# Norms of the first recurrence: four heads' sums side by side, spread by row groups, and the queries' norm folded into the output's

## What was changed

The sums of four heads go into one bank, each on its own 32 partitions: `four_sums` multiplies by 32 columns of ones instead of 128. For the keys, ScalarE takes logarithm and exponential once for four heads, and `spread` brings the result of each group of 32 partitions to 128 partitions by a matmul that contracts over these 32 rows with a matrix whose first row is ones; the result stays in PSUM, where VectorE reads it. The queries aren't normalised any more: their sums, times EPS * 128 * 128 with EPS added first, are kept in a spare tile (both groups of four in one bank, in alternate halves of each 32 partitions) and are added to the sums of the output's squares in place of its EPS. The output's norm uses the same two steps, and its second spread comes one `z` projection later.

```diff
 CONST_128 = [..., "strict64",
-             "incl64"]
+             "incl64", "half_sums", "first_of32", "middle_of32"]
+    m["half_sums"] = (c >= 16) & (c < 32)
+    m["first_of32"] = j % 32 == 0
+    m["middle_of32"] = j % 32 == 16
...
+            def four_sums(out, sel, tiles, squared, n0, start=True, stop=True):
+                for q in range(HALF):
+                    pe.wait_ge(squared, n0 + q + 1)
+                    ins = mm(out[32 * q:32 * q + 32, :], sel, tile(tiles[q]), start=start, stop=stop)
+                return ins
+            def spread(name, g, src, sel, banks=ALL_BANKS):
+                for q in range(HALF):
+                    b = slice(32 * q, 32 * q + 32)
+                    begin(name, HALF * g + q, banks)
+                    end(mm(pst(name, HALF * g + q), const(sel)[b, :], src[b, :], start=True, stop=True))
...
                 project("qkv", h_mix, 4, i0=12)
-                unit_sums(0)
+                key_sums(0)
                 project("abkr", h_mix, 1)
+                key_spread(0)
                 project("qkv", h_mix, 1, i0=0)
                 narrow_turn("ab", ("abkr", 0), tile(V0 + 7), 16)
-                unit_sums(1)
+                key_sums(1)
                 project("qkv", h_mix, 1, i0=1)
+                key_spread(1)
...
                 project("qkv", h_mix, 1, i0=16, banks=(0,))
-                unit_sums(2)
+                query_sums(0)
                 project("qkv", h_mix, 1, i0=17, banks=(3,))
-                unit_sums(3)
+                query_sums(1)
...
                 project("z", h_mix, 1, banks=(3,))
-                for h in range(H):
-                    column_sums("onorm", h, [tile(24 + h % 4)], [(sem("onorm_sq"), h + 1)], banks=(6, 7, 0, 2, 1, 4, 5))
-                project("z", h_mix, 4, i0=1)
+                output_sums(0)
+                project("z", h_mix, 1, i0=1, banks=(0,))
+                output_sums(1)
+                output_spread(0)
+                project("z", h_mix, 1, i0=2, banks=(6,))
+                output_spread(1)
+                project("z", h_mix, 2, i0=3)
...
# ScalarE
-                def unit_rstds(g): ...     # 4 logarithms, 4 exponentials, for 4 groups of 4 heads
+                def key_rstds(g):          # 2 groups
+                    filled(act, "l2", g)
+                    link(af(tile(28 + g), pst("l2", g), ACT.Ln, bias=col("eps")), *read("l2", g))
+                    link(af(tile(28 + g), tile(28 + g), ACT.Exp, scale=-0.5), sem("l2_rstd"), g + 1)
...
-                act.wait_ge(sem("qk_normed"), 16)
                 act.wait_ge(sem("unit_rows"), 2)
...
-                    rstds("onorm", range(4 * g, 4 * g + 4), (28, 29, 30, 31), 1.0 / P, sem("o_rstd"), sem("o_scaled"))
+                    emptied(act, "onorm", g)
+                    link(af(tile(28 + g), tile(28 + g), ACT.Ln, scale=1.0 / P))
+                    link(af(tile(28 + g), tile(28 + g), ACT.Exp, scale=-0.5), sem("o_rstd"), g + 1)
...
# VectorE
-                        link(tt(tile(Q0 + i), tile(Q0 + i), tile(28 + n % 4), ALU.mult), sem("qk_normed"), n + 1)
+                        link(tt(tile(Q0 + i), tile(Q0 + i), pst("l2_unit", n), ALU.mult), *read("l2_unit", n))
...
+                filled(dve, "l2_query")
+                link(ts(tile(EXTRA), pst("l2_query"), EPS, EPS * P * P, ALU.add, ALU.mult), *read("l2_query"))
...
+                for g in range(2):
+                    filled(dve, "onorm", g)
+                    link(tt(tile(28 + g), pst("onorm", g), tile(EXTRA), ALU.add), *read("onorm", g))
                 for h in range(H):
-                    link(stt(tile(V0 + h), tile(V0 + h), col("dn_norm"), tile(28 + h % 4), ALU.mult, ALU.mult), sem("o_scaled"), h + 1)
+                    link(stt(tile(V0 + h), tile(V0 + h), col("dn_norm"), pst("onorm_unit", h), ALU.mult, ALU.mult), *read("onorm_unit", h))
...
# GpSimd: the queries' heads are no longer multiplied
-                    link(tt(x, x, tile(28 + n % 4), ALU.mult), sem("qk_normed"), n + 1)
```

More of the change, by code:

```diff
@@ L35 @@
 SLOTS = 3
-DUE_AT = {("z", 1): (("p5", 2, 1), 0), ("z", 2): ("onorm", 7), ("ai", 1): ("gmean", 0)}
+DUE_AT = {("z", 1): (("p5", 2, 1), 0), ("z", 2): ("onorm", 1), ("ai", 1): ("gmean", 0)}
 ADA_BASE = (8, 16, 34, 42, 8, 32, 40, 32, 40, 32, 40, 32)
@@ L141 @@
 ALL_BANKS, CHAIN_BANKS, DENSE_BANKS = tuple(range(8)), tuple(range(6)), (6, 7)
-STEP_BANKS, OUT_BANKS, SUM_BANKS = (0, 1, 2, 3), (4, 5), (1, 2, 4, 5)
+STEP_BANKS, OUT_BANKS = (0, 1, 2, 3), (4, 5)
 RM_BANKS = ((1, 2), (3, 4), (7, 0), (1, 2))
@@ L539, in column_sums, with half_sums @@
                 end(ins)
+            def half_sums(second):
+                return const("half_sums")[:, 0:32] if second else const("half_sums")[:, 16:48]
+            def four_sums(out, sel, tiles, squared, n0, start=True, stop=True):
[8 more added lines that the diff above has]
+                    end(mm(pst(name, HALF * g + q), const(sel)[b, :], src[b, :], start=True, stop=True))
             def halves(qt):
@@ L667, in block_1, with key_sums, key_spread, query_sums @@
                 pe.wait_ge(consts_in, 16)
-                def unit_sums(g):
-                    for n in range(4 * g, 4 * g + 4):
-                        column_sums("l2", n, [tile(24 + n % 4)], [(sem("l2_sq"), n + 1)], banks=ALL_BANKS if g < 2 else SUM_BANKS)
+                def key_sums(g):
+                    begin("l2", g)
+                    end(four_sums(pst("l2", g), const("ones")[:, 0:32], (24, 25, 26, 27), sem("l2_sq"), HALF * g))
+                def key_spread(g):
+                    pe.wait_ge(sem("l2_rstd"), g + 1)
+                    spread("l2_unit", g, tile(28 + g), "first_of32")
+                def query_sums(g):
+                    if g == 0:
+                        begin("l2_query", 0, (1,))
+                    end(four_sums(pst("l2_query"), half_sums(g), (24, 25, 26, 27), sem("l2_sq"), H + HALF * g, start=(g == 0), stop=(g == 1)),
+                        ("l2_query", 0), g)
+                def output_sums(g):
+                    begin("onorm", g, (6, 7))
+                    end(four_sums(pst("onorm", g), half_sums(g), (24, 25, 26, 27), sem("onorm_sq"), HALF * g))
+                def output_spread(g):
+                    pe.wait_ge(sem("o_rstd"), g + 1)
+                    spread("onorm_unit", g, tile(28 + g), "middle_of32" if g else "first_of32", banks=(1, 2, 4, 5))
                 def head_products(what, t, hf, banks):
@@ L710, in block_1 @@
                     for hf in range(2):
-                        pe.wait_ge(sem("qk_normed"), 4 * hf + 4)
+                        if t == 0:
+                            for h in range(HALF * hf, HALF * hf + HALF):
+                                emptied(pe, "l2_unit", h)
                         head_products("kk", t, hf, ALL_BANKS)
@@ L797, in block_1 @@
                 dense(8)
-                pe.wait_ge(sem("qk_normed"), 16)
+                pe.wait_ge(sem("conv_silu"), 16)
                 for t in range(NT):
@@ L1582, in conv_tap @@
                     link(nc.scalar.mul(tile(Q0 + i), pst("qkv", i), col("conv", 4 * i + 3)), sem("conv_tap"), n - 10)
[L1584 to L1587, removed]
+                def key_rstds(g):
+                    filled(act, "l2", g)
+                    link(af(tile(28 + g), pst("l2", g), ACT.Ln, bias=col("eps")), *read("l2", g))
+                    link(af(tile(28 + g), tile(28 + g), ACT.Exp, scale=-0.5), sem("l2_rstd"), g + 1)
                 for n in range(8):
                     conv_silu(n)
-                unit_rstds(0)
+                logarithm_next()
+                key_rstds(0)
                 filled(act, "abkr")
@@ L1601, in block_1 @@
                 link(af(sm4[:, AB_B, :, :], sm4[:, AB_E, :, :], ACT.Ln, bias=col("one")), sem("ab_act"), 1)
-                rstds("l2", range(4, 8), (28, 29, 30, 31), 1.0, sem("l2_rstd"), sem("qk_normed"))
+                key_rstds(1)
                 conv_silu(9)
@@ L1626, in block_1 @@
                 conv_silu(15)
-                unit_rstds(2)
                 conv_silu(16)
@@ L1631, in block_1 @@
                 conv_tap(18)
-                unit_rstds(3)
                 conv_silu(18)
@@ L1693, in block_1 @@
                     filled(act, "mq", i)
-                    if i == 0:
-                        act.wait_ge(sem("o_scaled"), 8)
                     if i == 8:
@@ L2221, in unit_heads @@
                         i = QKV_ORDER[n]
-                        dve.wait_ge(sem("l2_rstd"), n + 1)
-                        link(tt(tile(Q0 + i), tile(Q0 + i), tile(28 + n % 4), ALU.mult), sem("qk_normed"), n + 1)
+                        filled(dve, "l2_unit", n)
+                        link(tt(tile(Q0 + i), tile(Q0 + i), pst("l2_unit", n), ALU.mult), *read("l2_unit", n))
                 def conv(n):
@@ L2345, in block_1 @@
                             link(v.tensor_copy(spare(ST + hf), heads4(("su", t, hf))), *read(("su", t, hf)))
+                for g in range(2):
```

(14 more changed lines are left out.)

## The computation

```python
qkv = jax.nn.silu(causal_dwconv(jnp.concatenate([dn_q, dn_k, dn_v], axis=-1), dn_conv_w[l]))
q_a = l2_norm(qkv[..., :DN_QK].reshape(B, S, DN_HEADS, DN_DK))         # x * rsqrt(sum(x*x) + EPS)
k_a = l2_norm(qkv[..., DN_QK:2 * DN_QK].reshape(B, S, DN_HEADS, DN_DK))
...
o_a = gated_delta_rule(q_a, k_a, v_a, g_a, beta_a)   # chunks of 64; linear in q, which is scaled by dk ** -0.5
o_a = rms_norm(o_a, dn_norm_w[l]) * jax.nn.silu(dn_z.reshape(B, S, DN_HEADS, DN_DV))
y_a = o_a.reshape(B, S, DN_V) @ w_out_dn[l]
```

## The kernel as it stood

| | us |
|---|---|
| median of 3 runs (1995.37 to 1996.31) | 1995.6 |
| profiled execution | 1995.78 |
| its span | 1994.0 |
| TensorE matmul busy | 1947.0 (98%) |
| VectorE, ScalarE, GpSimd busy | 906.6, 822.7, 973.0 |
| `column_sums` with tiles and constants (L537), 120 records, busy | 54.7 |

### Profiler output for the unedited kernel

One profiled execution on the slowest core, in us unless ns is written; L12 is line 12 of the kernel. 1 busy time (PEld: TensorE's weight loads), 2 busy tenths in 40 slices (PEclk: granted clock), 3 DMA queues, 4 the chain that ended last, 5 costly groups with the idle time before them and its releaser, 6 DMA issues.

```text
span 1994.0 us, 26299 instructions
## 1 busy us (share of the span) xinstructions
PE 1947.0 (98%) x10206; PEld 1579.3 (79%) x10206; DVE 906.6 (45%) x1475; ACT 822.7 (41%) x1095; POOL 973.0 (49%) x754
## 2 busy tenths in 40 slices
PE   6999999999999999999999999999999999999997
PEld 3787888867788878888888779878877888888886
DVE  2678659965431332222102985469955521111101
ACT  4568342366552333232223755243346643232321
POOL 3647335643144555655655670043542556655662
PEclk9999999999999999999999999999999999999999
DMA  7312045431122422323233320034321322223222
GB/s 291 106 64 77 31 175 211 177 102 43 43 78 91 148 70 100 106 85 106 86 110 132 123 67 23 12 111 106 106 85 43 127 88 103 101 89 106 101 93 82
DMA packets 30828, 199.41 MB, mean 100 GB/s; under 512 B 5488, under 2 KB 7664, under 8 KB 9712
## 3 DMA queue, kind: packets, MB, share of 16 engines
q1 hardware_dynamic: 30704, 197.72, 28.4%
HBM read 188.79 MB, written 4.19 MB: 97 GB/s over the span
## 4 chain that ended last, share of the span: by engine, by line
PE 90%; DVE 3%; POOL 2%; ACT 2%; DMA 1%; issue 1%; SPq 0%; DVEq 0%; POOLq 0%; ACTq 0%
PE ps L461 24%; PE ps L463 23%; PE ps L462 23%; PE ps L537 2%; PE ps L479 1%; PE ps L480 1%; POOL WL L2746 1%; PE ps L937 1%; PE ps L924 1%; PE ps L567 1%; PE ps L502 1%; PE ps L677 1%; DMA ar<-ada_dram 1%; DVE ar L2094 1%; PE ps L929 1%
## 5 line engine op out<-in xcount | busy, mean ns | idle before, releaser
L2746 POOL TENSOR_TENSOR WL<-raw,WH 128x512 fp32r<-128x512 f32 x588 | 786.0, 1337 | 840.6 <-ACT WH L1426 797.8
L461 PE MATMUL ps<-hH,WH 128*128 128x512 f32 x1560 | 618.5, 396 | 2.6 <-ACT ar L1490 1.6
L463 PE MATMUL ps<-hH,WL 128*128 128x512 f32 x1560 | 607.7, 390 | 0.0
L462 PE MATMUL ps<-arR,WH 128*128 128x512 f32 x1352 | 526.0, 389 | 0.0
L1426 ACT CAST WH<-raw 128x2048 fp32r<-128x2048 f32 x147 | 280.8, 1911 | 471.0 <-DMA raw<-panels_dram 469.6
L461 PEld LDWEIGHTS ps<-hH,WH 128*128 128x128 f32 x1560 | 292.8, 188 | 74.8 <-issue 11.8
L463 PEld LDWEIGHTS ps<-hH,WL 128*128 128x128 f32 x1560 | 292.8, 188 | 62.1
L462 PE MATMUL ps<-xL,WH 128*128 128x512 f32 x792 | 308.8, 390 | 0.0
L462 PEld LDWEIGHTS ps<-arR,WH 128*128 128x128 f32 x1352 | 253.8, 188 | 53.2 <-issue 0.5
L461 PE MATMUL ps<-arR,WH 128*128 128x512 f32 x584 | 228.0, 390 | 0.0
L463 PE MATMUL ps<-arR,WL 128*128 128x512 f32 x584 | 227.2, 389 | 0.0
(11 more groups left out here) (401 smaller groups left out, 2319.4 us busy)
## 6 DMA issues: line engine op xcount, KB each, us to landing
raw<-panels_dram SPq DMA_DIRECT2D x145, 1024.0 KB, 4.9
ar<-ada_dram SPq DMA_DIRECT2D x12, 2048.0 KB, 12.1
xT<-xT_dram SPq DMA_DIRECT2D x2, 2048.0 KB, 9.0
out_dram<-xT SPq DMA_DIRECT2D x8, 512.0 KB, 2.8
ar<-ar SPq DMA_DIRECT2D x12, 256.0 KB, 7.2
xT<-out_dram SPq DMA_DIRECT2D x1, 2048.0 KB, 9.3
wide<-wide_dram SPq DMA_DIRECT2D x1, 1024.0 KB, 5.9
ar<-ar SPq DMA_DIRECT2D x8, 128.0 KB, 4.5
```

The costliest lines, as they stand in the source:

```text
L461: mm(out, lhs[0], rhs[0], start=first, stop=False)
L462: mm(out, lhs[0], rhs[1], start=False, stop=False)
L463: return mm(out, lhs[1], rhs[0], start=False, stop=final)
L2746: ins = tt(WL[:, n % SLOTS, c], raw[:, n % SLOTS, c], WH[:, n % SLOTS, c].bitcast(F32), ALU.subtract)
```

## Forecast, written ahead of the run

TensorE, 98% busy, was taken to bound the kernel: 11.5 us of matmuls saved, plus 1.6 us of an old wait, less 3.6 us for running into other engines, gives 9.5 us off and 1986 us, range 1981.5 to 1993.

## Timing with the edit

Run time stayed within half a per cent, up by 0.32%.

The changed kernel takes 2002.1 us (median of seven runs, 2001.2 to 2003.6) against 1995.6 us: a ratio of 1.0032, 95% interval 1.0023 to 1.0042. It is slower by 0.3%, where 0.5% faster was forecast. The runs of the changed kernel spread over 2.4 us, those of the kernel before over 0.9 us; beside the later runs the kernel before took 1995.4 and 1995.3 us (medians of 18 and 21 runs, 1994.4 to 2001.0).

A forecast was written before the change was run, and what follows sets the result against it.

The forecast's parts named there:

- ten rounds: Norms after the change: six rounds of four sums and four of four spreads, each 0.95 us if overlapping, 9.5 us together.
- the 24 sums: Norms before the change: 24 full fp32 matmuls on TensorE at 0.88 us each, 21 us in all.
- a case with two: Evidence for row groups overlapping: eight passes over 256 columns took 1.14 us, against 1.76 us one after another.
- strongest way to the other side: At the spreads: four row groups run one after another, 16 spreads cost 14 us, new round trips add waits; 2001 us.
- I take 3 to 4 us off: Loss where TensorE runs into other engines, at the inverse's joins and around 300 to 320 us; 3.6 us in the sum.
- a wait of 2.7 us: TensorE's wait for VectorE before the change, which the forecast placed at the joins of the inverse.
- the joins of the inverse: TensorE gets there some 8 us earlier, but VectorE, 18.5 of 20 us busy ahead of them, hardly gets quicker.
- The wait of 1.6 us on ScalarE's logarithms: TensorE's wait before the change; should mostly go, since two logarithms stand for eight; 1.6 us gained.
- VectorE is 19.3 of 20 us busy: Around 300 to 320 us, VectorE's start on its work hangs on the new, later spread; part of the 3.6 us.

## Looking back

### Why the prediction was wrong

**The main cause.** TensorE has less to do, but it was not the only engine near its limit around the norms. Where its shorter work no longer covered what the others were doing, it waited for them, 14.3 us from 80 to 320 us instead of 5.9, and in four stretches there it worked at half clock, 13.3 us in all, which costs 6.7 us. These two, 15.1 us, are more than the 8.2 us that the fewer matmuls save in these stages, and so the changed kernel falls back 6.9 us between the keys' first sums and the first modulation. Two runs bear on it. Kept busy with matmuls of no use in its four waits, the changed kernel took 1996.1 us instead of 2002.1, and about 4 us of that show in the three stages whose clock stayed up (1.0, 1.5 and 1.55 us). With the waits of the output's norm gone, by another bank for the fourth z projection and half of VectorE's products for the modulation left out, it took 1994.35 us. That the waits for the keys and the queries cost what the trace shows was not shown by a run without them.

**The price of the rounds was nearly right.** The forecast put ten rounds at 9.5 us and the 24 sums at 21 us. Measured are 1.00 us for four sums side by side and 1.07 us for four spreads, 10.3 us in all, against 20.6 us. Of this saving, for which the forecast had 11.5 us, 8.2 us are left in the stages, mostly since the second round for the queries did not run as one. The row groups, for which only a case with two had been seen, overlap four at a time: its strongest way to the other side, that they run one after another, did not happen, so the time it gave, 2001 us, is close to the measured one by chance.

**The step that failed** is "I take 3 to 4 us off": what TensorE would lose by running into other engines. The forecast was 11.5 us of matmuls, plus 1.6 us of an old wait, less 3.6 us for this. Measured up to the first modulation are 8.2 us, plus 2.6 us of old waits gone, less 17.7 us: 11.0 us of new waits (5.8, 2.3, 1.8 and 1.1) and 6.7 us of slow clock. It failed at three points.

First, the clock had no term at all. The trace of before shows 1.00 through these stages, even around a wait of 2.7 us. After the change, the same wait of 2.7 us is followed by a stretch at 1.2 GHz. The granted clock also fell with waits of 2.3 and 5.8 us, and 2.9 us behind one of 1.8 us.

Second, the places. The forecast had TensorE at the joins of the inverse 8 us earlier, to wait there for VectorE, and took a wait of 2.7 us in the kernel before as a sign of it. That wait isn't at the joins: it stands 24 us behind the first of them, at the products of the queries with the keys. And TensorE reached the first join 2.2 us later than before, at 198.3 us, so this limit was not met. The new waits came at the keys' second spread (ScalarE's exponential), at the queries' second sum (GpSimd's squares) and at the fourth z projection. Before, four sums took 3.4 us, and the squares for the last two came while the first two ran. A round of 1 us needs all four at once: in the changed kernel two sums ran, and the others stood 2.3 us. Moving that sum behind the next projection gave 2001.5 us: its wait went, and one of 2.2 us for GpSimd's weight panel came close to its place.

Third, the bank. The wait of 1.6 us on ScalarE's logarithms did go, as forecast, but one of 5.8 us came: the fourth z projection has the bank of the third, whose SiLU stood behind the cast of a panel still on its way. A list of banks in the diff, with the round over all eight behind it, showed this ahead of the run. It was not worked out.

**One place was named rightly and priced too low.** The forecast noted that VectorE is 19.3 of 20 us busy behind the norm of the output, and this limit lay right behind the bank's. With another bank, the fourth projection no longer waited, and the kernel still took 2002.3 us, since TensorE then waited 4.8 us for VectorE's products and fell to half clock once more: more than the 3 to 4 us set aside for all places together. With these products halved as well, the kernel took 1994.35 us, and the output's norm and the modulations together 122.2 us, against 129.6 us in the changed kernel and 126.1 us in the kernel before. So in these stages the saving, 3.9 us, is there, and VectorE is what it is lost to.

**What stays open.** The stretch at half clock in the keys' stage stayed when its wait was filled. It lies behind a round of spreads and 16 passes of eight columns. These alone don't bring it about: the same 16 passes in the kernel before, and the round and the passes in the kernel with a projection moved ahead of them, left the clock at 2.4 GHz. What does was not found. Whether an order exists in which the keys' and queries' norms gain wasn't found: putting a projection ahead of the keys' second spread, with the queries' second sum and the bank moved as well, took 2003.7 us, with 5.1 us of waiting for VectorE.

### What to carry to other kernels

Where TensorE is 98% busy and the others keep up just in time, microseconds taken from it are worth only what the next engine in each stage has to spare; read for each place what the shortened work was covering, such as squares that arrived while earlier sums ran. Write down the bank of each job around a moved one: a bank given by name next to a round over all banks can make a projection wait for the one just before it. Count a new wait of about 2 us on TensorE as up to 3.5 us: three filled waits gave back 1.0 to 1.6 us of slow clock each, though one of 2.7 us in the kernel before and one of 1.9 us after the move of the bank had no slow clock behind them.

### What the runs showed of the hardware that was not expected

The granted clock is not settled by the length of one wait: behind a wait of 2.71 us in the kernel before it stayed at 2.4 GHz, and behind one of 2.72 us at the same job after the change it was 1.2 GHz. TensorE's rows, before and then after:

```profile
219.93 2.05 PE L677 MATMUL ps<-ar 128*128 128x128 f32 x16 [2.71 <-DVE ar L2304]
```

```profile
221.13 3.59 PE L721 MATMUL ps<-ar 128*128 128x128 f32 x16 [2.72 <-DVE ar L2357]
```

In the kernel with its waits filled it fell in the keys' stage with no wait of over 1.1 us near it, behind a round over 32 rows and 16 passes of eight columns. The Trainium skill (TensorE: Matmul & The Clock Gate, What's actually happening) has it that the throttled state is the default and activity releases it. The filled waits agree: in three of four the clock stayed up.

VectorE's products of two operands in SBUF took 0.88 us each in one group of seven and 1.69 us each in another, for the same 128 x 512. The timeline of VectorE before, two groups of seven, and of GpSimd in the same stretch:

```profile
337.39 11.86 DVE L2196 SCALAR_TENSOR_TENSOR ar<-ar,st 128x512 f32<-128x512 f32 x7
...
350.46 6.13 DVE L2196 SCALAR_TENSOR_TENSOR ar<-ar,st 128x512 f32<-128x512 f32 x7
```

```profile
335.29 6.60 POOL L2746 TENSOR_TENSOR WL<-raw,WH 128x512 fp32r<-128x512 f32 x4 [4.66 <-ACT WH L1426]
342.26 6.43 POOL L2746 TENSOR_TENSOR WL<-raw,WH 128x512 fp32r<-128x512 f32 x4 [0.37 <-ACT WH L1426]
348.77 2.55 POOL L2851 TENSOR_TENSOR ar<-ar 128x512 f32<-128x512 f32 x2
```

The slow seven lie under GpSimd's splits of the panels, the quick seven start as GpSimd is about to fall idle. The Trainium skill (GPSIMD Engine Reference, Specifications) says that GpSimd shares its SBUF interfaces with VectorE and contends with instructions of two SBUF inputs; these rows agree, though no run took the splits away. So a move of a panel's split may also move the speed of the engine that TensorE waits for: with the bank of the fourth z projection changed, the seven products that TensorE waited 2.9 us for took 10.98 us under splits, and 6.38 us in the changed kernel.
